# Plain fp32 operands in the row and column halves of the array, in place of split halves, in a decoder step's attention

### What does this kernel compute?

```python
def dsa_project(h, w_in):                    # 16 q heads, 4 k and v heads, 8 indexer heads of 64
    p = h @ w_in
    q, k, v, qi, ki, wi = jnp.split(p, o, axis=-1)
    ...
def index_scores(qi, wi, ki):
    s = jnp.einsum('bthd,bsd->bths', qi, ki)
    return jnp.einsum('bths,bth->bts', jax.nn.relu(s), wi)
def sparse_attend(q, k_sel, v_sel, valid):   # the 256 best keys of index_scores, causal
    s = jnp.einsum('btngd,btknd->btngk', q, k_sel) * (HEAD_DIM ** -0.5)
    s = jnp.where(valid[:, :, None, None, :], s, -jnp.inf)
    p = jax.nn.softmax(s, axis=-1)
    return jnp.einsum('btngk,btknd->btngd', p, v_sel)
```

### What was edited?

The projection writes q, k, v and the indexer's q and k once, as fp32, in place of high and low halves. A score matmul is plain fp32 with 64 rows; two heads stand in the two row halves and write two pairs of PSUM banks. A values matmul is plain fp32 with 64 columns; two KV heads stand in the two column halves. The unit of the prompt's attention becomes a pair of KV heads, in four slots of two heads. The copies of transposed probabilities alternate between ScalarE and VectorE; the low halves, and GpSimd's additions of the two output halves, are gone. The buffers of probabilities go from 12 to 16 heads.

```diff
 # projection: one evacuation and one store for each chunk
-                        sp.dma_start(d.halves[split_tile(m), 0, :, col], shi[:, q, :].bitcast(F32)).then_inc(split_out[q], 16)
-                        sp.dma_start(d.halves[split_tile(m), 1, :, col], slo[:, q, :].bitcast(F32)).then_inc(split_out[q], 16)
+                    sp.dma_start(f32_dst(m)[:, ch * CH:(ch + 1) * CH], sf[:, n % 6, :]).then_inc(f32_out[n % 6], 16)
...
 # index phase, TensorE (two heads of a pair j; NIH = 8)
-                    if n >= 2:
-                        pe.wait_ge(r_ready, n - 1)
+                    n = NIH * i + 2 * j
+                    if n >= 2:
+                        pe.wait_ge(r_ready, n)
                     for k0 in range(0, L, 512):
-                        pe.matmul(out, qst[:, i % 2, h, :], kst[:, 0, k0:k0 + w], start=True, stop=False)
-                        last = pe.matmul(out, qst[:, i % 2, h, :], kst[:, 1, k0:k0 + w], start=False, stop=True)
+                        for a in range(2):
+                            rows = slice(64 * a, 64 * a + 64)
+                            last = pe.matmul(c.ps[:, 2 * a + k0 // 512, 0:w], qst[rows, i % 2, j, :], kst[rows, k0:k0 + w], start=True, stop=True)
...
 # index phase, VectorE
-                    link(dve.tensor_copy(c.vst[:, i, :, 0:HD], v))
-                    dve.tensor_tensor(c.vst[:, i, :, HD:P], v, c.vst[:, i, :, 0:HD].bitcast(F32), ALU.subtract)
+                    dve.tensor_copy(c.vst[:, i], v)
...
 # prompt's attention, TensorE
-                if n >= 2:
-                    pe.wait_ge(m_ready, n - 1)
+                if s:
+                    pe.wait_ge(m_ready, 2 * s)
                 for k0 in range(0, L, 512):
-                    pe.matmul(out, qst[:, i % 3, g, :], kst[:, v, 0, k0:k0 + w], start=True, stop=False)
-                    last = pe.matmul(out, qst[:, i % 3, g, :], kst[:, v, 1, k0:k0 + w], start=False, stop=True)
+                    for a in range(2):
+                        rows = slice(64 * a, 64 * a + 64)
+                        last = pe.matmul(c.ps[:, 2 * a + k0 // 512, 0:w], qst[rows, i % 3, sp, :], kst[rows, 2 * vp + sp // 2, k0:k0 + w],
+                                         start=True, stop=True)
...
-                pe.matmul(out, c.vst[:, kt, v, :], pthi[:, t % 3, :], start=(kt == 0), stop=False)
-                pe.matmul(out, c.vst[:, kt, v, :], ptlo[:, t % 3, :], start=False, stop=(kt == q)).then_inc(pv_done, 1)
+                for vl in range(2):
+                    last = pe.matmul(c.ps[64 * vl:64 * vl + 64, 6 + i % 2, :], c.vst[:, kt, 2 * vp + vl, :], place(i, vl, kt),
+                                     start=(kt == 0), stop=(kt == q))
+                last.then_inc(pv_done, 1)
+            scores(0)
+            for s in SLOTS:
+                if s + 1 < 4 * NP:
+                    scores(s + 1)
+                for i, vl, kt in share(s):
+                    turn(i, vl, kt)
+                    if vl and kt:
+                        values(i, kt - 1)
+                    if vl and kt == pairs[i][0]:
+                        values(i, kt)
...
 # prompt's attention, VectorE: masks of the slot's two heads, then its copies
-                dve.tensor_tensor(ptlo[:, t % 3, :], c.ps[:, 4 + t % 2, :], pthi[:, t % 3, :].bitcast(F32), ALU.subtract).then_inc(lo_ready, 1)
+                for j, vl, kt in share(s):
+                    t = turns(j, vl)[kt]
+                    if t % 2:
+                        dve.wait_ge(t_ready, t + 1)
+                        wait_place(dve, j, vl, kt)
+                        dve.tensor_copy(place(j, vl, kt), c.ps[:, 4 + t % 2, :]).then_inc(dve_copied, 1)
...
 # prompt's attention, GpSimd
-                    pool.tensor_tensor(dst, dst, olo[64 * a:64 * a + 64, i % 4], ALU.add).then_inc(o_summed, 1)
```

More of the change, by code:

```diff
@@ L761, in projection_phase @@
         w_hi, w_lo, ready = sem("w_hi"), sem("w_lo"), sem("ready")
[L762 to L765, removed]
+        evac = sem("evac")
+        f32_out = [sem(f"f32_out{i}") for i in range(6)]
+        x_out, tab_ready, page_ready = sem("x_out"), sem("tab_ready"), sem("page_ready")
         block = ctx.enter_context(nc.Block())
-        def split_tile(m):
-            return m if m < 8 else KTILE + m - 8 if m < 10 else QITILE + m - 12 if 12 <= m < 16 else KITILE if m == 16 else None
         def f32_dst(m):
-            return d.o_kT[m - 8] if 8 <= m < 10 else d.o_vT[m - 10] if 10 <= m < 12 else d.kiwi if m == 16 else None
+            return d.qf[m] if m < 8 else d.o_kT[m - 8] if m < 10 else d.o_vT[m - 10] if m < 12 else d.qf[m - 4] if m < 16 else d.kiwi
         MS = list(range(17))
-        n_split = [m for m in MS if split_tile(m) is not None]
-        n_f32 = [m for m in MS if f32_dst(m) is not None]
-        samples = [m for m in MS if m < 8 or 12 <= m < 16]
         @block.sync
@@ L790, in _ @@
                 for ch in range(NCH):
[L791 to L795, removed]
-                        sp.dma_start(d.halves[split_tile(m), 0, :, col], shi[:, q, :].bitcast(F32)).then_inc(split_out[q], 16)
-                        sp.dma_start(d.halves[split_tile(m), 1, :, col], slo[:, q, :].bitcast(F32)).then_inc(split_out[q], 16)
[L798 to L802, removed]
+                    n = 3 * m + ch
+                    sp.wait_ge(evac, n + 1)
+                    sp.dma_start(f32_dst(m)[:, ch * CH:(ch + 1) * CH], sf[:, n % 6, :]).then_inc(f32_out[n % 6], 16)
             sp.wait_ge(x_out, 16 * KD)
-            for q in range(3):
-                sp.wait_ge(split_out[q], 32 * len(n_split))
-                sp.wait_ge(f32_out[q], 16 * len(n_f32))
+            for i in range(6):
+                sp.wait_ge(f32_out[i], 16 * len(range(i, 3 * len(MS), 6)))
         @block.scalar
@@ L820, in _ @@
                 for ch in range(NCH):
[L821 to L840, removed]
+                    n = 3 * m + ch
+                    act.wait_ge(ready, n + 1)
+                    if n >= 6:
+                        act.wait_ge(f32_out[n % 6], 16 * (n // 6))
+                    act.activation(sf[:, n % 6, :], c.ps[:, n % 6, 0:CH], ACT.Copy).then_inc(evac, 1)
         @block.gpsimd
@@ L889, in _ @@
             norm.dve_all(dve)
[L890 to L898, removed]
 def index_phase(nc, c, d):
@@ L906, in index_phase @@
         sc = sb("sc", [P, SCW])
-        kst = sb("kst", [P, 2, SEQ], F32R)
-        qst = sb("qst", [P, 2, NIH, P], F32R)
+        kst = sb("kst", [P, SEQ])
+        qst = sb("qst", [P, 2, NIH // 2, P])
         rel = sb("rel", [P, 3, SEQ])
@@ L949, in _ @@
             for half in range(2):
-                for part_ in range(2):
-                    sp.dma_start(kst[64 * half:64 * half + 64, part_, :].bitcast(F32), d.halves[KITILE, part_, 0:64, 0:SEQ]).then_inc(stack_ready, 16)
+                sp.dma_start(kst[64 * half:64 * half + 64, :], d.kiwi[0:64, 0:SEQ]).then_inc(stack_ready, 16)
             for i, q in enumerate(BLK):
@@ L954, in _ @@
                     sp.wait_ge(s_ready, NIH * (i - 1))
[L955 to L959, removed]
+                sp.dma_start(qst[:, i % 2], d.qf[8:12, :, q * P:(q + 1) * P].rearrange("j p n -> p j n")).then_inc(q_ready[i % 2], 16)
             sp.wait_ge(tok_ready, 32)
@@ L963, in _ @@
             for half in range(2):
[L964 to L968, removed]
+                for a in range(2):
+                    src = d.o_kT[:, 64 * a:64 * a + 64, 0:SEQ].rearrange("j d n -> d j n")
+                    dst = c.kst[64 * half:64 * half + 64].rearrange("d (j a) n -> d a j n", a=2)[:, a]
+                    sp.dma_start(dst, src).then_inc(k_in, 16)
             for u in range(MU):
@@ L979, in _ @@
             sp.wait_ge(ki_out, 16)
-            sp.wait_ge(k_in, 128)
+            sp.wait_ge(k_in, 64)
         @block.gpsimd
@@ L1045, in _ @@
                 pe.transpose(c.ps[0:n, 6 + i % 2, 256:384], kiwi[:, col], c.ident[:, :]).then_inc(tr_ready, 1)
-            pe.wait_ge(stack_ready, 64)
-            n = 0
+            pe.wait_ge(stack_ready, 32)
             for i, q in enumerate(BLK):
-                pe.wait_ge(q_ready[i % 2], 64 * (i // 2 + 1))
+                pe.wait_ge(q_ready[i % 2], 16 * (i // 2 + 1))
                 L = (q + 1) * P
-                for h in range(NIH):
+                for j in range(NIH // 2):
+                    n = NIH * i + 2 * j
                     if n >= 2:
-                        pe.wait_ge(r_ready, n - 1)
+                        pe.wait_ge(r_ready, n)
                     for k0 in range(0, L, 512):
                         w = min(512, L - k0)
-                        out = c.ps[:, 2 * (n % 2) + k0 // 512, 0:w]
-                        pe.matmul(out, qst[:, i % 2, h, :], kst[:, 0, k0:k0 + w], start=True, stop=False)
-                        last = pe.matmul(out, qst[:, i % 2, h, :], kst[:, 1, k0:k0 + w], start=False, stop=True)
-                    last.then_inc(s_ready, 1)
-                    n += 1
+                        for a in range(2):
```

(244 more changed lines are left out.)

13 lines of the change are left out of this document (4 added, 9 removed).

### What does the profiler show before the change?

The page is one execution under the profiler, slowest core; times in us unless marked ns, Lnnn a source line. Parts: engine busy times, 40 slices in busy tenths (PEclk is TensorE's granted clock), DMA queues, the critical chain, the costliest instruction groups (busy, mean ns, idle before and its releaser), DMA issues. The chain is left out here.

```text
span 3025.1 us, 40642 instructions
## 1 busy us (share of the span) xinstructions
PE 2520.1 (83%) x14573; PEld 2225.2 (74%) x14573; DVE 1439.8 (48%) x3100; ACT 694.4 (23%) x1162; POOL 744.9 (25%) x557
## 2 busy tenths in 40 slices
PE   7866999999999689784312789697869999999995
PEld 3446999999999589741112567345869999999994
DVE  2747333333333730179997578344273333333336
ACT  2113111111110322150001888312131111111101
POOL 0223121121121235410000677521131211221110
PEclk9887999999999799896655999888979999999997
DMA  9421111111110234552121110571011111111101
GB/s 368 166 94 56 42 42 42 42 42 69 42 42 14 99 113 162 152 121 81 56 69 28 39 32 16 182 268 56 29 56 42 42 42 42 42 64 47 42 14 57
DMA packets 89864, 230.67 MB, mean 76 GB/s; under 512 B 15764, under 2 KB 52724, under 8 KB 73396
## 3 DMA queue, kind: packets, MB, share of 16 engines
q1 hardware_dynamic: 75856, 205.33, 19.6%
q0 software_dynamic: 10400, 22.18, 2.3%
q10 hardware_dynamic: 3524, 2.07, 0.2%
HBM read 200.77 MB, written 28.76 MB: 76 GB/s over the span
## 5 line engine op out<-in xcount | busy, mean ns | idle before, releaser
L676 PE MATMUL ps<-f_hhi,f_whi 128*128 128x352 f32 x2112 | 687.2, 325 | 33.9 <-DVE f_hlo L348 18.4
L677 PE MATMUL ps<-f_hhi,f_wlo 128*128 128x352 f32 x2112 | 681.7, 323 | 0.0
L678 PE MATMUL ps<-f_hlo,f_whi 128*128 128x352 f32 x2112 | 680.9, 322 | 0.0
L647 POOL TENSOR_TENSOR f_wlo<-f_raw,f_whi 128x2048 fp32r<-128x2048 f32 x66 | 304.0, 4607 | 1110.1 <-ACT f_whi L623 1110.1
L80 DVE SCALAR_TENSOR_TENSOR xT<-ps,mod,xT 128x352 f32<-128x352 f32 (+1 forms) x576 | 327.9, 572 | 219.8 <-PE ps L698 121.4
L676 PEld LDWEIGHTS ps<-f_hhi,f_whi 128*128 128x128 f32 x2112 | 400.4, 190 | 37.6 <-DVE f_hlo L348 37.6
L677 PEld LDWEIGHTS ps<-f_hhi,f_wlo 128*128 128x128 f32 x2112 | 401.0, 190 | 0.0
L678 PEld LDWEIGHTS ps<-f_hlo,f_whi 128*128 128x128 f32 x2112 | 400.1, 189 | 0.0
L696 PE MATMUL ps<-f_ahi,f_whi 128*128 128x352 f32 x1056 | 340.6, 323 | 0.0
L697 PE MATMUL ps<-f_ahi,f_wlo 128*128 128x352 f32 x1056 | 338.3, 320 | 0.0
L698 PE MATMUL ps<-f_alo,f_whi 128*128 128x352 f32 x1056 | 338.1, 320 | 0.0
(11 more groups left out here) (307 smaller groups left out, 3939.0 us busy)
## 6 DMA issues: line engine op xcount, KB each, us to landing
f_raw<-in_ffn SPq DMA_DIRECT2D x66, 1024.0 KB, 4.8
ada_raw<-in_ada SPq DMA_DIRECT2D x36, 1024.0 KB, 5.0
sa_kv<-in_ckv POOLq DMA_DIRECT2D x54, 256.0 KB, 4.3
ix_vT<-in_ada SPq DMA_DIRECT2D x12, 1024.0 KB, 4.8
sa_kv<-in_ckv SPq DMA_DIRECT2D x42, 256.0 KB, 4.4
pj_raw<-in_win SPq DMA_DIRECT2D x9, 1024.0 KB, 5.8
pa_qst<-halves SPq DMA_DIRECT2D x128, 64.0 KB, 2.4
halves<-pj_shi SPq DMA_DIRECT2D x45, 176.0 KB, 1.9
```

Source lines behind the costliest of these rows:

```text
L647: pool.tensor_tensor(wlo[:, a, :], raw[:, a % 2, :], whi[:, a, :].bitcast(F32), ALU.subtract).then_inc(w_lo, 1)
L676: pe.matmul(c.ps[:, bank, 0:CH], hi[:, k, side, :], hhi[:, k, col], start=(k == 0), stop=False)
L677: pe.matmul(c.ps[:, bank, 0:CH], lo[:, k, side, :], hhi[:, k, col], start=False, stop=False)
L678: last = pe.matmul(c.ps[:, bank, 0:CH], hi[:, k, side, :], hlo[:, k, col], start=False, stop=(k == KD - 1))
```

### How fast was the old version?

| what | us |
|---|---|
| median of three runs | 3026.8 (3026.77 to 3029.12) |
| span of the profiled execution | 3025.1 |
| time of that execution | not recorded apart from the three runs (3026.77, 3026.8, 3029.12) |
| index scores, first score matmul to last | 1290.3 to 1343.5 |
| prompt's attention, first score matmul to the last of its block | 1641.9 to about 1895 |
| TensorE busy over the span | 2520.1 (83%) |
| VectorE, ScalarE, GpSimd busy | 1439.8, 694.4, 744.9 |

### What happened to the run time?

Slower: a run takes 3.2% more time than it did.

The changed kernel takes 3124.03 us (median of four runs, 3119.67 to 3126.65) against 3026.81 us: 1.0321 times the time before (95% interval 1.0308 to 1.0333), 97 us slower.

A forecast was written before the change was run, and what follows sets the result against it. It took TensorE to bound both rebuilt stages, with the change adding a score-bank handover that chains masks, scores, transposes and copies. 3026.8 + 67 (attention) + 25 (index scores) - 8 (loads, V copies) gave about 3110 us, range 3040 to 3185.

The forecast's parts named there:

- TensorE bounds the stages, and its own work hardly moves: Attention and index scores: TensorE busy 84 of 90 and 56 of 60 us; two heads cost about 1.0 us as before.
- The removed split work lies beside the path: Both rebuilt stages: low halves, GpSimd's additions and half of the stores and loads lie mostly beside TensorE's path.
- The handover costs 60 to 75 us in the prompt's attention: Prompt's attention: next scores wait until both masks are done, chaining masks, scores, transposes and copies; 60 to 75 us over blocks.
- slots of 7 to 9 us at 1024 keys: Prompt's attention: masks, scores, last copy, transposes and values in series take 7 to 9 us, against about 5.7 before.
- For few keys the two are even: Prompt's attention, blocks with few keys: the chained slot takes about as long as two heads did before.
- The index scores lose 25 us: Index scores: two relus of 1.03 us stand in series with the scores in the same way, 25 us more.
- Lighter loads and V copies give back 8 us: Loads and V copies become lighter with the change, which gives back about 8 us.
- The way it might have ended on the other side: Prompt's attention: removed work had kept TensorE waiting and values fill gaps; some 20 us shed, 3005 us; faster had chance 0.14.

### Why was the prediction right?

It said slower, 3110 us, within 3040 to 3185; the kernel took 3124.03 us. The main cause of the 97 us is the one it named, the handover of the score banks: since both heads of a slot are scored at once and fill all four banks, TensorE may not score the next two heads before both masks are done, and it queues the transposes behind those scores, so that masks, scores, transposes and copies stand in one chain. Put into the kernel before as a changed wait and nothing else, the handover cost 113 us; taken out of the changed kernel where at most 512 keys leave banks free, it gave back 27 us. That leaves the blocks with more keys, where the banks can't be doubled: they grew by 71.5 us with the change (157.4 to 228.9) and by 77.3 with the changed wait alone.

Point by point:

- "TensorE bounds the stages, and its own work hardly moves": right to within some 15 us. Two heads of 1024 keys take 1.99 us as plain fp32 in the row halves; as split halves in `float32r` they took eight matmuls at some 0.235 us, 1.88 us. The Trainium skill, TensorEngine Tiling (Array Packing), section Key Properties, says that tiles operate independently; the eight records in 1.99 us agree for the row halves. Over the prompt's attention TensorE's busy time rose from 229 to 272 us, but with the changed wait alone, and its work as before, it rose to 258 at nearly the same lowered clock (0.86, against 0.84).
- "The removed split work lies beside the path": right. VectorE, ScalarE and GpSimd lost 32, 75 and 45 us of work in the prompt's attention, and it took 362 us in place of 275; with the changed wait and all of that work kept it took 372, only 10 more (net of what the new matmuls cost).
- "The handover costs 60 to 75 us in the prompt's attention": right in its mechanism, too small in its size. This is the mis-sized term of the sum, put at 67 us and measured at 87. Its slots of 7 to 9 us at 1024 keys were measured at 7.5 to 11.2 (starts of the masks). It summed durations from rows at a clock of 0.95 to 1.00, while the granted clock of the stage fell from 0.95 to 0.84 with the gaps; with the gaps partly filled by idle transposes the stage took 18 us less, at a clock of 0.99 in the blocks above 512 keys. And 12 of the 87 us arose in the short blocks, for which it foresaw nothing (next point).
- "For few keys the two are even": wrong. Blocks with at most 512 keys took 105 us in place of 93. The granted clock was 0.73 over these blocks (0.87 before), and 0.50, the 1.2 GHz level, in the first two (0.50 and 0.77 before); how much of the 12 us it made wasn't isolated.
- "The index scores lose 25 us": nearly right, 30.2. Scores (1.99 us) and rectifying (1.94) take turns for every two heads. The changed wait alone, in the kernel before, cost 18.4 us there; in that run the second head of two could still be scored during the first one's rectifying, which the changed kernel's order of matmuls hardly allows. That this makes the other 12 us is argued, not shown.
- "Lighter loads and V copies give back 8 us": right, 6.8 us between the projection and the first index score. Not foreseen were another 9.9 us in the samples' attention. There the granted clock of the middle stretch was 0.89 before and 0.97 after. This can't be put down to the change: with the same code in that stage it took 160.2, 163.7, 168.0 and 169.6 us in the four traces of the changed kernel and its variants, and 170.1, 164.1 and 170.4 in the three of the kernel before and its variants. So it is partly luck that the total came out only 14 us above 3110; without these 9.9 us it would have been some 24.
- The way it might have ended on the other side, by which the removed work had kept TensorE waiting and the stage shed 20 us, didn't happen. With a second set of score banks the four short blocks took 73 us, 20 less than before the change, so the new scheme can win where a slot has slack. But that run kept four heads in flight where the kernel before has two, so it doesn't show how much of the 20 us comes from the work removed.

Cutting each mask to the last 128 keys of its block settles that masks are on the path now and hardly were before: the same work left out saved 57 us in the changed kernel and 10 in the old one. In the blocks above 512 keys some 31 of 71.5 us remain undivided among the other links of the chain, the clock and the tile switches.

### What carries over to other kernels?

Before two heads are scored at once, count the PSUM banks that a step in flight holds: if it holds all of them, the producer waits for the whole consumer, and work queued behind the producer in program order joins the chain, however idle the engines look. The test is cheap: tighten the wait in the old kernel, with nothing else changed, and see what it costs. Work taken off engines beside the path gave next to nothing here, and gaps on TensorE cost twice, as idle time and as a lower clock after them: the same scores of two heads took 2.53 us after a gap of 3.20 us and 1.99 us after one of 0.55.

### What did the runs show of the hardware that wasn't expected?

A switch between tile shapes seems to show in the timeline. Four transposes on the whole array, followed by values on the whole array, took 0.35 us to the next start in the kernel before:

```profile
1843.93 0.60 PE L1327 MATMUL ps<-ident,pa_pr 128*128 128x128 f32 x4
1844.28 0.47 PE L1338 MATMUL ps<-pa_pthi,vst 128*128 128x512 f32 x1
```

Followed by values in the column halves, they took 0.58 us in the kernel after:

```profile
1961.13 0.66 PE L1285 MATMUL ps<-ident,pa_pr 128*128 128x128 f32 x4
...
1961.71 1.08 PE L1296 MATMUL ps<-pa_pt,vst 128*64 128x512 f32 x4
```

The 0.23 us more, times the 58 places where values follow transposes in this stage, are an estimate of 13 us of TensorE's time, not all of it on the path. No run isolated it, and the second matmul differs in its type too (plain fp32 in place of `float32r`). The Trainium skill, TensorEngine Tiling (Array Packing), section Key Properties, says that a change of tiling mode drains TensorE; the 0.58 against 0.35 us agrees, as far as it is the switch.

Work added to TensorE made a kernel faster: 343 idle transposes in its gaps shortened the prompt's attention from 362.0 to 344.2 us, and in the blocks above 512 keys the granted clock rose from 0.89 to 0.99.
